# RWKV head pairs: the 16x16 diagonal blocks of the triangular inverse on VectorE, and another place for some of the next pair's projections

### What is the reference?

```python
def step(state, inp):                       # per head, state 64x64
    r_t, w_t, k_t, v_t, kk_t, b_t = inp
    sa = jnp.einsum('bhij,bhj->bhi', state, -kk_t)
    state = (state * w_t[:, :, None, :]
             + sa[..., None] * b_t[:, :, None, :]
             + v_t[..., None] * k_t[:, :, None, :])
    y_t = jnp.einsum('bhij,bhj->bhi', state, r_t)
    return state, y_t
_, y = lax.scan(step, state0, (tm(r), tm(decay), tm(k), tm(v), tm(kk), tm(kk * a)))
mean = jnp.mean(y, axis=-1, keepdims=True)
var = jnp.mean(jnp.square(y - mean), axis=-1, keepdims=True)
y = (y - mean) * lax.rsqrt(var + GN_EPS)
```

### What does the change do?

- A row of products A (unmasked) now precedes all the products Q. Eight ScalarE copies pack the 16x16 diagonal blocks of A into one tile; VectorE transposes it, inverts all 16x16 blocks of the pair there in lanes, and transposes the result back. Levels 0 to 3 are gone, and level 4 starts from it. Its second operand Xc comes from the same transposes, and so level 4 waits for no transpose.
- The attention products that stood in level 1 and the first 12 projection steps now stand ahead of level 4; 7 follow among the levels 4 to 6. So 19 steps lie ahead of the recurrence, 24 in it, 4 behind the mean sums, and 1 behind the variance sums.
- The GpSimd identity for each pair is gone, T16 is a tile shared with the second block, and its setup moves to the front.

```diff
+            for c in range(NT):
+                for h in range(2):
+                    mm = pe.matmul(ps[:, 4 + h, cs], AR[r, c, 0, :], BK[r, 0, cs], start=True, stop=True)
+            mm.then_inc(*rw_pe.step("A"))
             ...
             attended((0, 1))
+            attended((2, 3)).then_inc(*rw_pe.step("sb O"))
...
-            among_levels(0, 2)
-            for lv in range(1, LEVELS):
+            among_levels(0, 12)
+            for lv in range(BASE, LEVELS):        # BASE = 4
...
-        AMONG = 14
-        SLOT = [14, 16, 18, 19, 21, 23, 25, 26, 28, 30, 31, 32, 34, 36, 37, 38, 40]
+        AMONG = 19
+        SLOT = [19, 21, 22, 23, 25, 27, 28, 29, 31, 33, 34, 35, 37, 39, 40, 41, 43]
...
-                next_products(n, 40, 44)          # behind the mean sums
+                next_products(n, 43, 47)
...
-                next_products(n, 44, 48)          # behind the variance sums
+                next_products(n, 47, 48)
...
+            act.wait_ge(*rw_pe.at("A", n))        # ScalarE
+            for swap in range(2):
+                for r in range(4):
+                    of = QUARTER[(r + 2 * swap) % 4]
+                    act.activation(into[QUARTER[r], swap], ps[of, 4:6, :]...[:, :, of]..., ACT.Copy).then_inc(*rw_act.step("packed"))
...
-            for h in range(2):                    # VectorE, level 0
-                hold(dve).then_inc(*rw_dve.step())
-                for q in HALF:
-                    dve.copy_predicated(TTc[q, h, :, :], repeat(quad[q, 0, 0, :], NT), Q[q, h, :, 0, q])
-            turned(1)
+            link(dve.tensor_tensor(sg, sg, gpair, ALU.mult), "silu g")    # was behind turned(1)
+            dve.wait_ge(*rw_act.at("packed", n))
+            link(dve.transpose(E1, packed))
+            own_rows(dve, rw_dve, lanes_rw, N_rw)
+            invert16(dve, rw_dve, N_rw, prod_rw, V_rw)
+            for q in range(2):
+                dve.tensor_scalar(spread_rw[q]...[:, :, 0, :], T16[:, 0:256]..., lane[:, 8 + 2 * q:9 + 2 * q], None, ALU.mult)
+            for q in range(2):
+                dve.transpose(Xq[:, q, :, :, :], spread_rw[q]...)
+            dve.transpose(TTc..., Xc[:, 0, :, :, :]...).then_inc(*rw_dve.step("based"))
+
+    def invert16(dve, S, N16, prod16, V16):
+        dve.tensor_copy(T16[:, 1:240:34], N16[:, 1:240:34]).then_inc(*S.step())
+        n4, t4 = sub16(N16, 4), sub16(T16, 4)
+        few = V16[:, 0:8].rearrange("p (b j) -> p b j", b=4)
+        link(dve.tensor_copy(t4[:, :, 0:2, 2:4], n4[:, :, 0:2, 2:4]))
+        link(dve.tensor_tensor(few, n4[:, :, 1, 2:4], t4[:, :, 0, 1:2].to_broadcast([P, 4, 2]), ALU.mult))
...
+        for n in (2, 1):
...
+            for b in range(n):
+                dve.tensor_tensor(pr[:, b], of, by, ALU.mult).then_inc(*S.step())
+            link(dve.tensor_reduce(vv..., pr..., X_AXIS, ALU.add))
...
```

More of the change, by code:

```diff
@@ L146, in build @@
     lane = sb("lane", [P, 64])
+    T16 = sb("T16", [P, 272])[:]
     lnshift = sb("lnshift", [P, 1])
@@ L454, in build @@
     Vc = take(2, NT, HD)
+    packed = gsum
+    lanes_rw = E1.rearrange("p (c h r) -> p c h r", c=16, h=2)
+    prod_rw, N_rw, V_rw = E2, E3[:, 0:272], E3[:, 300:364]
+    spread_rw = [kk, tmp2[:, 0, :]]
+    Xc = sig.rearrange("p j t -> p (j t)").rearrange("p (s h c t) -> p s h c t", s=2, h=2, c=NT)
+    Xq = sig.rearrange("p j t -> p (j t)").rearrange("p (m q h c) -> p q c h m", m=16, q=2, h=2)
     HALF = (slice(0, HD), slice(HD, P))
@@ L509, in mixed_part, with sub16, own_rows, link @@
         return mm
+    BASE = 4
+    def sub16(ap, n):
+        h = 8 // n
+        return ap.rearrange("p (b x) -> p b x", b=n)[:, :, 0:32 * h].rearrange("p b (j i) -> p b j i", i=16)
+    def own_rows(dve, S, lanes, N16):
+        def link(ins):
+            ins.then_inc(*S.step())
+            dve.wait_ge(*S.last())
+        own = N16[:, 0:256].rearrange("p (c r) -> p c r", c=16)
+        link(dve.tensor_scalar(own, lanes[:, :, 0, :], lane[:, 12:13], None, ALU.mult))
+        link(dve.scalar_tensor_tensor(out=own, in0=lanes[:, :, 1, :], scalar=lane[:, 13:14], in1=own, op0=ALU.mult, op1=ALU.add))
@@ new lines, in invert16, with link @@
+    def invert16(dve, S, N16, prod16, V16):
+        def link(ins):
+            ins.then_inc(*S.step())
+            dve.wait_ge(*S.last())
+        dve.tensor_copy(T16[:, 1:240:34], N16[:, 1:240:34]).then_inc(*S.step())
[3 more added lines that the diff above has]
+        link(dve.tensor_tensor(few, n4[:, :, 1, 2:4], t4[:, :, 0, 1:2].to_broadcast([P, 4, 2]), ALU.mult))
+        link(dve.tensor_tensor(t4[:, :, 0, 2:4], t4[:, :, 0, 2:4], few, ALU.add))
+        link(dve.tensor_tensor(few, t4[:, :, 0:2, 2], t4[:, :, 2, 3:4].to_broadcast([P, 4, 2]), ALU.mult))
+        link(dve.tensor_tensor(t4[:, :, 0:2, 3], t4[:, :, 0:2, 3], few, ALU.add))
+        for n in (2, 1):
+            h = 8 // n
+            nn, tt = sub16(N16, n), sub16(T16, n)
+            pr = prod16[:, 0:n * h ** 3].rearrange("p (b j r k) -> p b j r k", b=n, j=h, r=h)
+            vv = V16[:, 0:n * h * h].rearrange("p (b j r) -> p b j r", b=n, j=h)
+            low, high = slice(0, h), slice(h, 2 * h)
+            for b in range(n):
+                of = nn[:, b, low, high].rearrange("p k r -> p r k").unsqueeze(1).to_broadcast([P, h, h, h])
+                by = tt[:, b, low, low].unsqueeze(2).to_broadcast([P, h, h, h])
+                dve.tensor_tensor(pr[:, b], of, by, ALU.mult).then_inc(*S.step())
+            dve.wait_ge(*S.last())
+            link(dve.tensor_reduce(vv.rearrange("p b j r -> p (b j r)"), pr.rearrange("p b j r k -> p (b j r) k"), X_AXIS, ALU.add))
+            for b in range(n):
+                of = tt[:, b, high, high].rearrange("p k r -> p r k").unsqueeze(1).to_broadcast([P, h, h, h])
+                by = vv[:, b, :, :].unsqueeze(2).to_broadcast([P, h, h, h])
+                dve.tensor_tensor(pr[:, b], of, by, ALU.mult).then_inc(*S.step())
+            dve.wait_ge(*S.last())
+            for b in range(n):
+                dve.tensor_reduce(tt[:, b, low, high], pr[:, b], X_AXIS, ALU.add).then_inc(*S.step("T16" if n == 1 else None))
+            dve.wait_ge(*S.last())
@@ L686, in body @@
                             mm.then_inc(*rw_pe.step(f"Q {h} {c}"))
-                for h in range(2):
[L688 to L691, removed]
             def flipped(h, name):
@@ L708, in among_levels @@
                     mixed_part(pe, 5 + e // 6, e % 6, e % 6 + 1)
-                if lo < ND <= hi:
-                    rw_pe.skip(NEXT[0][2])
+                for s in range(lo, hi):
+                    if s % ND == ND - 1:
+                        rw_pe.skip(NEXT[s // ND][2])
             def attended(js):
@@ L755, in body @@
                         flipped(h, f"T {h} {lv}")
[L756 to L760, removed]
+                if lv == BASE:
+                    among_levels(12, 13)
+                if joined:
                     pe.wait_ge(*rw_act.at("sb O^2", n))
                     pe.matmul(ps[:, 0, :], pairs[:], osq, start=True, stop=True).then_inc(*rw_pe.step("sb O sums"))
-                    among_levels(9, 10)
+                    among_levels(15, 16)
                 if top:
-                    among_levels(12, 13)
+                    among_levels(17, 18)
                 for h in range(2):
                     pe.wait_ge(*rw_act.at(f"T {h} {lv}" if top else f"V {h} {lv}", n))
-                    if not top:
+                    if joined:
                         pe.wait_ge(*rw_dve.at(f"turned {h} {lv}", n))
@@ L773, in body @@
                             for q, o in (HALF, HALF[::-1]):
-                                pe.matmul(straight(h, k + 2)[q, :], Tc[q, h, k, :], Vc[q, h, k, :], start=True, stop=True)
-                                mm = pe.matmul(crossed(h, k + 2)[o, :], Tc[q, h, k + 2, :], Vc[q, h, k + 2, :], start=True, stop=True)
+                                pe.matmul(straight(h, k + 2)[q, :], Xc[q, 0, h, k, :], Vc[q, h, k, :], start=True, stop=True)
+                                mm = pe.matmul(crossed(h, k + 2)[o, :], Xc[q, 1, h, k + 2, :], Vc[q, h, k + 2, :], start=True, stop=True)
                     else:
@@ L783, in body @@
                     mm.then_inc(*rw_pe.step(f"TT {h} {lv}"))
[L784 to L788, removed]
+                if lv == BASE:
+                    among_levels(13, 15)
+                if joined:
+                    among_levels(16, 17)
+            among_levels(18, AMONG)
             for h in range(2):
@@ L931, in body @@
                    .then_inc(*rw_act.step(f"tok {c}"))
+            act.wait_ge(*rw_pe.at("A", n))
+            into = packed.rearrange("p (c h s m) -> p s m h c", c=16, h=2, s=2)
+            for swap in range(2):
+                for r in range(4):
+                    of = QUARTER[(r + 2 * swap) % 4]
+                    act.activation(into[QUARTER[r], swap], ps[of, 4:6, :].rearrange("p b (c t) -> p (b c) t", c=NT)[:, :, of].rearrange("p m (h c) -> p m h c", h=2),
```

(67 more changed lines are left out.)

34 lines of the change are left out of this document (3 added, 31 removed).

### What did one profiled run look like?

How to read it: one execution, slowest core, us unless ns; L and a number is a source line. 1 busy time by engine, 2 the same in 40 slices (tenths; PEclk the granted TensorE clock), 3 DMA queues, 4 the chain that set the end, 5 groups by cost and what they waited for, 6 DMA issues and landing times.

```text
span 1587.7 us, 30161 instructions
## 1 busy us (share of the span) xinstructions
PE 1484.8 (94%) x11822; PEld 898.8 (57%) x11822; DVE 869.8 (55%) x1936; ACT 662.9 (42%) x1338; POOL 124.1 (8%) x312
## 2 busy tenths in 40 slices
PE   5999999999999999999999999998999798777898
PEld 2465465555654665767767676767544554333443
DVE  1365382652834487888888797988304621111173
ACT  3162351531612467685766758685100111111123
POOL 7101001010010000000000000000000122121100
PEclk9999999999999999999999999999999699999999
DMA  9440220210210320311112120310363699999841
GB/s 356 137 110 2 53 54 0 66 41 23 99 46 14 111 81 27 108 53 55 54 54 73 36 81 28 108 46 9 120 255 127 236 403 421 420 421 421 344 159 53
DMA packets 105497, 210.47 MB, mean 133 GB/s; under 512 B 10382, under 2 KB 78195, under 8 KB 92088
## 3 DMA queue, kind: packets, MB, share of 16 engines
q1 hardware_dynamic: 99316, 197.46, 34.4%
q0 software_dynamic: 4896, 8.40, 1.4%
q10 hardware_dynamic: 1188, 3.28, 0.6%
HBM read 203.73 MB, written 14.81 MB: 138 GB/s over the span
## 4 chain that ended last, share of the span: by engine, by line
PE 55%; DMA 9%; ACT 2%; DVE 2%; issue 1%; SPq 0%; POOL 0%; DVEq 0%; ACTq 0%; POOLq 0%
PE ps L1529 10%; DMA W<-in_moe_w_up_dram 9%; PE ps L1562 6%; PE ps L2674 6%; PE ps L3279 4%; PE ps L3094 4%; PE ps L1549 3%; PE ps L508 2%; PE ps L1593 2%; PE ps L1615 2%; PE ps L1603 1%; PE ps L1731 1%; PE ps L3107 1%; PE ps L1574 1%; PE ps L1578 1%; PE ps L2555 1%
## 5 line engine op out<-in xcount | busy, mean ns | idle before, releaser
L1529 PE MATMUL ps<-hT,W 128*128 128x512 f32 x400 | 180.9, 596 | 0.3 <-ACT arena L1934 0.3
L596 PE MATMUL ps<-hT,W 128*128 128x512 f32 x288 | 143.3, 612 | 0.0
L1529 PEld LDWEIGHTS ps<-hT,W 128*128 128x128 f32 x400 | 75.2, 192 | 83.2 <-issue 82.4
L1562 PE MATMUL ps<-W,hT 128*128 128x256 f32 x512 | 114.3, 379 | 0.0
L1562 PEld LDWEIGHTS ps<-W,hT 128*128 128x128 f32 x512 | 95.6, 190 | 12.5 <-issue 0.5
L2175 DVE SCALAR_TENSOR_TENSOR arena<-ps,arena 128x510 f32<-128x510 f32 (+1 forms) x128 | 95.5, 746 | 12.9 <-ACT arena L1869 9.6
L2674 PE MATMUL ps<-W,yT 128*128 128x512 f32 x216 | 93.1, 592 | 1.1 <-ACT yT L1972 1.1
L3169 ACT ACTIVATE arena<-arena 128x256 f32<-128x256 f32 x48 | 20.0, 417 | 135.2 <-DVE arena L2799 134.2
L2674 PEld LDWEIGHTS ps<-W,yT 128*128 128x128 f32 x216 | 40.9, 190 | 52.0 <-issue 52.0
L3094 PE MATMUL ps<-W,yT 128*32 128x256 f32 x1024 | 57.9, 380 | 12.6 <-DMA W<-in_moe_w_gate_dram 6.5
L596 PEld LDWEIGHTS ps<-hT,W 128*128 128x128 f32 x288 | 48.5, 190 | 37.4 <-issue 32.2
(11 more groups left out here) (575 smaller groups left out, 2970.7 us busy)
## 6 DMA issues: line engine op xcount, KB each, us to landing
W<-in_w_in_dram SPq DMA_DIRECT2D x33, 512.0 KB, 6.7
W<-in_gdn_w_in_dram SPq DMA_DIRECT2D x16, 1024.0 KB, 7.2
arena<-in_moe_w_up_dram SPq DMA_DIRECT2D x16, 1024.0 KB, 25.1
arena<-in_moe_w_down_dram SPq DMA_DIRECT2D x16, 1024.0 KB, 24.8
W<-in_moe_w_up_dram SPq DMA_DIRECT2D x16, 1024.0 KB, 25.6
W<-in_moe_w_down_dram SPq DMA_DIRECT2D x16, 1024.0 KB, 25.1
W<-in_moe_w_gate_dram SPq DMA_DIRECT2D x16, 1024.0 KB, 25.2
arena<-in_moe_w_gate_dram SPq DMA_DIRECT2D x14, 1024.0 KB, 25.9
```

Source lines behind the costliest of these rows:

```text
L596: mm = pe.matmul(ps[:, 5 + i % 2, :], w[:, k, j, :], hT[:, k, :], start=(k == 0), stop=(k == ND - 1))
L1529: mm = pe.matmul(ps[:, bank_of(s, j), :], wg[:, k, j * P:(j + 1) * P], hT[:, k, :], start=(k == 0), stop=(k == ND - 1))
L1562: mm = pe.matmul(ps[:, 4 if t < 2 else 1, 256 * (t % 2):256 * (t % 2) + 256], hT[:, k, t * P:(t + 1) * P], wz[:, k, :], start=(k == 0), st ...
```

### What were the times without the change?

| what | value |
|---|---|
| median of 3 runs | 1593.51 us |
| the profiled execution | 1589.42 us, span 1587.7 us |
| TensorE busy | 1484.8 us (94%) |
| VectorE busy | 869.8 us (55%) |
| second pair, 218.0 to 237.0 us (Q, A, levels 0 to 3) | TensorE 18.93 of 19.00 us, VectorE 16.62 |
| second pair, 237.0 to 250.1 us (levels 4 to 6) | TensorE 13.10 of 13.10 us, VectorE 5.38 |
| second pair, 250.1 to 281.8 us (recurrence) | TensorE 31.70 of 31.70 us, VectorE 4.25 |
| second pair, 281.8 to 295.4 us (mean, variance, next pair's first products) | TensorE 12.74 of 13.60 us, VectorE 4.99 |

### What was predicted before the run?

TensorE was taken to bound Q to the recurrence's end, unless VectorE ends a wait later. Three pairs at -3.4 us and the last pair's 0.7 us or nothing sum to -9.5 us; about one off gives 1585 us, between 1578 and 1593.

### Did it help?

Change in run time: -0.87%.

| | before | after |
|---|---|---|
| median of five runs | 1590.18 us (1586.49 to 1593.68) | 1577.26 us (1574.39 to 1579.26) |
| ratio, with its 95% interval | | 0.9913 (0.9890 to 0.9935) |
| span of the profiled execution | 1587.7 us | 1575.5 us |
| TensorE busy, instructions | 1484.8 us, 11822 | 1466.4 us, 11054 |
| VectorE busy | 869.8 us | 863.7 us |

The runs beside the kernel after bring the kernel before to 1590.18 us, 3.3 us under the median that the prediction starts from. The medians differ by 12.9 us, the profiled spans by 12.2 us.

The account below looks back on a forecast made before the run.

Parts of the forecast that it names:

- the last sum: Whole kernel: -3.4 us in three pairs and the last pair's cost sum to -9.5 us; about one off gives 1585 us.
- the base: Whole kernel: the median of the kernel before that the forecast was counted from, 1593.51 us.
- gaps in VectorE's chain: VectorE's inversion chain ahead of level 4: about one us of the -9.5 us sum is taken off for gaps.
- the last pair was to cost 0.7 us or nothing: Last pair, which has no projections: it pays about 0.7 us or nothing.
- the delay of the masks: Ahead of the masks: products A first delay Q and the masks by about 1.3 us, 0.3 for each of four chunks.
- The sum of one pair: Each of three pairs: 0.7 later level 4, 1.7 and 2.35 given back, together -3.4 us.
- Two steps fewer behind the levels: Recurrence behind level 4's stretch: two projection steps fewer, 1.7 us less.
- Fewer steps behind the variance sums: Behind the variance sums: three steps go, 2.6 us; VectorE's wait of 2.35 us for TensorE is given back.
- Level 4 was to start 0.7 us later: Start of level 4: near 237.6 against just under 237.0 now, so 0.7 us later; levels 4 to 6 keep their length.
- The chain of VectorE behind the masks: Between masks and level 4: the 0.7 us gate product, then the second block's chain of 11.3 us.
- TensorE was to idle about a microsecond: Ahead of level 4: TensorE finishes its twelve steps about a microsecond before VectorE has the blocks, and idles.
- The way to a slower time: Packing copies on ScalarE: 1.5 us each, not about 0.3; level 4 6 us late in four pairs, about 1605 us.

### Why was the prediction right on the direction and the size of a pair, and 7.7 us too high?

The main cause of the gain: in each of the three pairs with projections 4.25 us of small products on TensorE, which bounds this stretch, are replaced by an inversion on VectorE, and the wait that this opens ahead of level 4 of the doubling is filled with five projection steps that TensorE has to do anyway. These three pairs take 10.97 us less (308.16 to 297.19 us, measured between VectorE's bonus products, one in each pair), and the kernel 12.9 us less (1590.18 to 1577.26 us). Neither half does it alone. With the inversion and the old places of the steps the kernel took 1601.07 us beside 1590.79 us of the kernel before; with the steps moved and the old inversion 1595.16 us, and the three pairs 308.35 us. The closest pair of runs: with the inversion, the old places, and five throwaway products of a step's size in the wait, the three pairs took 309.07 us. Level 4 starts there as late as in the change (21.62 and 21.63 us behind the second pair's bonus product) and the clock ahead of it and behind it is 1.00 in both; with five real steps in that wait the three pairs take 297.19 us.

The step that failed is the last sum, from -3.4 us in each pair to 1585 us. Its largest error is the base: 1593.51 us instead of 1590.18, 3.3 of the 7.7 us. Another 2.7 us are terms that made the gain too small: about one us of it was given up for gaps in VectorE's chain, which came out 0.17 us longer in a pair than was taken for it; the last pair was to cost 0.7 us or nothing and gave back 0.27; and the delay of the masks was taken as 1.3 us and measured 0.89, most of why a pair gained 3.61 us instead of 3.4.

- **The sum of one pair, forecast as 0.7 - 1.7 - 2.35 = -3.4 us, measured as -3.61 us: right.** Two steps fewer behind the levels were to give 1.7 us; measured were 0.94 between level 4's start and VectorE's normalization of the attention output in the recurrence's first chunk, and 0.85 from there to the mean sums. Fewer steps behind the variance sums were to give back VectorE's wait of 2.35 us: that stretch is 2.22 us shorter, and with the three steps put back (and TensorE kept busy in the wait, so that its clock stays up) the wait was back with 2.36 us and the three pairs cost 6.79 us more, 2.26 each.
- **Level 4 was to start 0.7 us later; it starts 0.4 us later.** The term that was mis-sized is the delay of the masks by the products A, taken as 1.3 us from 0.3 us for each of four chunks. The first mask starts 0.89 us later in the pair (4.41 us behind the bonus product instead of 3.52). From the first mask to level 4's start it is then 17.22 us, where it was 17.72. The chain of VectorE behind the masks was taken from the second block, which inverts its blocks in the same way, as 12.0 us with the gate product, and measured 12.17; TensorE was to idle about a microsecond ahead of level 4, and idled 0.75 us.
- **The last pair was to pay 0.7 us or nothing; it is 0.27 us shorter** (58.71 to 58.44 us). The forecast gave it a later level 4 and no gain. It left out that seven instead of six of its twelve output-projection parts now lie ahead of level 4. And the wait that is filled in the other pairs is open here: TensorE idles 4.81 us ahead of level 4 and works the next 4 us at half its clock. No run separates what these two are worth. More parts ahead of level 4 in this pair were not tried; where such a wait was filled in the other pairs, the clock alone gave back 2.1 us, so some 2 us may lie here, an estimate from that run.
- **"About one off for gaps in the chain" was needless.** The whole chain took 12.17 us against 12.0, and that is in the -3.61 us already.
- **The sum of these:** 0.77 us in three pairs, 0.97 in the last, 1.00 for the gaps, and 0.96 us outside the pairs make the 3.7 us between the 8.5 us forecast and the 12.2 us of the spans (the medians differ by 0.7 us more). What lies outside is a net of two parts that the change doesn't explain: 1.83 us more at the start, where the profile after has a granted clock of 0.50 to 0.91 at 34 to 39 us, as have two of the five experiments' profiles, and the one before 1.00; and 2.79 us less behind the pairs, of which 1.5 us in the second block's first products up to its gate sums (12.77 us before, 11.24 after), where the profile before has a clock of 0.84 to 0.91 and the one after 1.00, both behind 1.31 us of idling. These can be read off, but why the clock fell in one and not in the other stays open. So about 1 us of the gain can't be put down to the change.
- **The base.** The forecast was counted from 1593.51 us, a median of three runs that lay 7 us apart; five runs gave 1590.18. That is 3.3 of the 7.7 us by which 1585.0 lies above 1577.26, which is also 0.7 us under the range. A range as narrow as this one had to allow for the spread of its base.
- **The way to a slower time, packing copies of 1.5 us each, did not come.** They take 0.61 us each instead of the 0.3 taken for them, and the eight end at 222.6, just ahead of the masks' end at 223.4. At 0.9 us each, from their start at 217.59, they would have ended at about 224.8 and kept VectorE's first transpose waiting, which starts at 224.16; that is an estimate from these rows.
- **What the forecast did not see at all is the clock.** It treated a wait of TensorE as its own length. With the inversion and seven steps ahead of level 4 instead of twelve, TensorE idled 4.99 us and then worked 5 us at half its clock. Five throwaway products in that wait brought the three pairs from 315.51 to 309.07 us, although TensorE did more (the kernel from 1601.07 to 1590.96 us, of which 6.4 us lie in these pairs). With nine steps ahead of it, three of them put back behind the variance sums, the wait was 3.28 us, the clock behind it 0.57, and the kernel took 1590.25 us; three throwaway products brought 1585.91, and the three pairs from 308.41 to 303.98 us. So the five steps ahead of level 4 are worth more than their own length: they also keep the clock at 1.00. In the change as made the wait is 0.75 us in the pairs with projections, and the clock behind it stays up. The forecast of these pairs has no term for the clock and came out all the same, because the wait stayed as short as it had said (about a microsecond): in that it was right without the reason.

The part of the profile after that shows this, windows of the second pair around level 4's start at 235.66 (columns: the stretch, its length, busy us and instructions of PE, PEld, DVE, ACT, POOL, the granted clock, the DMA share, GB/s):

```profile
234.00:236.00 2.00, 1.25 (x24) 0.45 (x26) 1.48 (x2) 0.00 (x0) 0.00 (x0) 1.00 0.00 0
236.00:240.00 4.00, 4.00 (x71) 1.87 (x61) 2.12 (x7) 0.66 (x2) 0.00 (x0) 1.00 0.00 0
```

TensorE is idle for 0.75 us here and works on at a clock of 1.00.

### What carries over to other kernels?

Where one engine is full, moving its small work to another engine pays only together with independent work to put into the wait that this opens; take that work from the place where the full engine makes the others wait, here from behind the variance sums. Moving such work alone, from one full stretch to another, gives nothing (308.35 against 308.16 us here). When a wait of TensorE is to come or go, read the granted clock behind it too: in the pairs with projections an idle time of 3.3 to 5 us cost another 1.5 to 2.1 us of slow products, and behind one of 0.75 us the clock stayed up. Read it in every copy of a loop's body: here the last pair, written out apart, kept a wait of 4.81 us and the low clock behind it.

### What did the runs show of the hardware that was not expected?

- TensorE's granted clock was 1.00 ahead of the wait, and 0.57 over the 4 us that followed 3.28 us of idling, 0.50 over the 5 us that followed 4.99 us; behind 0.73 to 0.77 us of idling it stayed at 1.00, in three kernels. In between, the length of one wait does not tell it. With the steps moved and the old inversion, the clock was 0.50 for 3 us behind 1.91 us of idling in the last pair, where TensorE was busy for 9.03 of the 12 us up to then, that wait among them. In the second block, behind the same 1.31 us of idling, it was 0.84 from 528 to 536 us in the profile before, and 1.00 over the same work in the one after.
- A ScalarE copy of 32 partitions by 256 elements, strided on both sides and read from where TensorE writes its sums, takes 607 ns, twice what was taken for it, and as much as a plain one of 128 partitions by 512 elements from there (595 ns, L1000).
- A VectorE transpose of 128x512 takes 0.71 us where its operands are plain (L1216, L1227) and 1.04 us at L1225, where they are written in a permuted order. In the second block the two kinds take 0.69 us (L2362 of the kernel before) and 1.06 us (L2359).

The rows for the last two, of the kernel after, from the views of one line each (columns: operation, count, least, median and largest ns, first and last start, forms):

```profile
L997 ACT ACTIVATE arena<-ps x32: 597/607/615, 118.5 to 420.1; 32x256 f32<-32x256 f32 x32
...
L1225 DVE STREAM_TRANSPOSE arena<-arena x8: 1002/1039/1077, 133.7 to 431.6; 128x512 f32<-128x512 f32 x8
```
